# Projecting q ahead of the shift in a transformer layer, and another order of the last slabs of w_o

**Profile.** The page is one execution under the profiler, slowest core; times in us unless marked ns, Lnnn a source line. Parts: engine busy times, 40 slices in busy tenths (PEclk is TensorE's granted clock), DMA queues, the critical chain, the costliest instruction groups (busy, mean ns, idle before and its releaser), DMA issues.

```text
span 1925.2 us, 22607 instructions; the slowest of 8 cores (1918.5 to 1925.2 us)
## 1 busy us (share of the span) xinstructions
PE 1814.2 (94%) x9236; PEld 867.3 (45%) x9236; DVE 411.3 (21%) x776; ACT 330.0 (17%) x668; POOL 121.6 (6%) x149
## 2 busy tenths in 40 slices
PE   2459999999999999997999999999999999999998
PEld 2324554654444444443554444444444444444443
DVE  2312210434152121223651111111111110001024
ACT  4101211753111111002552000000000000001010
POOL 1000000100000000000010000000000000000000
PEclk9668999999999999998999999999999999999999
DMA  9999798778897766975869756876677645546747
GB/s 239 170 171 191 117 166 144 123 121 142 137 163 130 130 110 110 149 160 121 200 132 116 86 58 79 85 82 62 77 88 76 65 64 86 93 74 111 106 115 262
DMA packets 157941, 236.21 MB, mean 123 GB/s; under 512 B 7888, under 2 KB 120592, under 8 KB 153232
## 3 DMA queue, kind: packets, MB, share of 16 engines
q0 software_dynamic: 146080, 181.15, 65.8%
q1 hardware_dynamic: 10608, 45.22, 7.2%
q10 hardware_dynamic: 1152, 8.39, 1.1%
HBM read 394.89 MB, written 21.00 MB: 216 GB/s over the span
## 4 chain that ended last, share of the span: by engine, by line
PE 86%; DMA 13%; issue 1%; DVE 0%; ACT 0%; SPq 0%; POOL 0%; DVEq 0%; ACTq 0%; POOLq 0%
PE bank L626 61%; PE bank L945 16%; DMA big<-w_ada 6%; PE bank L627 4%; DMA big<-w_in 3%; DMA big<-w_o 2%; DMA big<-biasT 1%; PE bank L679 1%; DMA big<-xin 1%; PE bank L893 1%; PE bank L793 1%; PE bank L604 1%; PE bank L619 0%; PE bank L591 0%; PE bank L768 0%
## 5 line engine op out<-in xcount | busy, mean ns | idle before, releaser
L626 PE MATMUL bank<-big 128*128 128x512 bf16 x5818 | 1313.9, 377 | 12.3 <-DMA big<-w_o 9.2
L626 PEld LDWEIGHTS bank<-big 128*128 128x128 bf16 x5818 | 567.9, 98 | 686.8 <-issue 23.6
L945 PE MATMUL bank<-big 128*128 128x512 bf16 x1408 | 304.1, 379 | 0.0
L945 PEld LDWEIGHTS bank<-big 128*128 128x128 bf16 x1408 | 137.8, 98 | 166.1
L1470 DVE TENSOR_TENSOR big<-bank,big 128x512 bf16<-128x512 f32 x88 | 60.9, 692 | 535.6 <-PE bank L627 535.6
L627 PE MATMUL bank<-big 128*128 128x512 bf16 (+1 forms) x422 | 159.1, 377 | 0.0
L1129 ACT ACTIVATE big<-bank 128x512 f32<-128x512 f32 x88 | 52.5, 598 | 541.6 <-PE bank L627 541.6
L1084 ACT ACTIVATE big<-bank 128x512 bf16<-128x512 f32 x64 | 38.2, 597 | 288.6 <-PE bank L627 288.6
L1482 DVE TENSOR_TENSOR big<-bank,big 128x512 f32<-128x512 f32 x32 | 22.1, 691 | 236.6 <-ACT big L1136 228.3
L533 POOL DMA_DIRECT2D big<-w_gate x22 | 25.1, 1143 | 625.6 <-PE bank L627 572.6
L627 PEld LDWEIGHTS bank<-big 128*128 128x128 bf16 x422 | 41.3, 98 | 48.9
(11 more groups left out here) (145 smaller groups left out, 772.7 us busy)
## 6 DMA issues: line engine op xcount, KB each, us to landing
big<-w_ada POOLq DMA_DIRECT2D x24, 2048.0 KB, 18.9
big<-w_in POOLq DMA_DIRECT2D x18, 2048.0 KB, 33.3
big<-w_gate POOLq DMA_DIRECT2D x22, 1024.0 KB, 15.4
big<-w_up POOLq DMA_DIRECT2D x22, 1024.0 KB, 19.6
big<-w_down POOLq DMA_DIRECT2D x14, 1408.0 KB, 11.5
big<-xin SPq DMA_DIRECT2D x18, 1024.0 KB, 11.8
x1s<-big ACTq DMA_DIRECT2D x8, 1024.0 KB, 5.4
big<-x1s SPq DMA_DIRECT2D x8, 1024.0 KB, 11.6
```

The source lines that it names most:

```text
L626: T.matmul(ps, lhsT=lhs(k), rhs=rhs(k), start=(k == 0), stop=False)
L945: mm = T.matmul(ps[:, :], lhsT=actT[t // 4][:, k0 + k, (t % 4) * 128:(t % 4 + 1) * 128], rhs=w[:, k, :], start=(kk == 0 and k == 0), stop= ...
```

**Old kernel.**

| what | before |
|---|---|
| median of 3 runs | 1927.25 us (1926.37 to 2069.23) |
| the profiled execution | 1926.22 us |
| its span, slowest core | 1925.2 us |
| spans of the 8 cores | 1918.5 to 1925.2 us |
| TensorE matmul busy | 1814.2 us, 94% of the span |
| VectorE, ScalarE busy | 411.3 us, 330.0 us |
| granted TensorE clock, 0 to 150 us | 0.73 of full speed |
| TensorE waits to 300 us for w_ada | 37.9 us |
| TensorE wait for w_o | 9.2 us |

**Task.**

```python
def modulation(cvec, w_ada, b_ada):
    m = (jax.nn.silu(cvec) @ w_ada + b_ada)[..., None, :]
    return jnp.split(m, N_MOD, axis=-1)
...
def in_projection(h, P):
    B, N, _ = h.shape
    q, k, v, u, vb, ga, gb = jnp.split(h @ P['w_in'], SPLITS, axis=-1)
...
def merge_branches(o_a, u, vb, ga, gb, P):
    o_b = spatial_gating(jax.nn.gelu(u), jax.nn.gelu(vb), P['ln_v'], P['w_s'], P['b_s'])
    m = jax.nn.sigmoid(ga) * (o_a @ P['w_pa']) + jax.nn.sigmoid(gb) * (o_b @ P['w_pb'])
    return m @ P['w_o']
...
def latent_layer(x, mods, k_ctx, v_ctx, P):
    sh1, sc1, g1, sh2, sc2, g2 = mods
    h = rms_norm(x, P['n_mix_pre']) * (1 + sc1) + sh1
    q, k, v, u, vb, ga, gb = in_projection(h, P)
    o_a = neighbourhood_attention(q, k, v, k_ctx, v_ctx, P['rpb'])
    y = merge_branches(o_a, u, vb, ga, gb, P)
    x = x + g1 * rms_norm(y, P['n_mix_post'])
    return ffn_residual(x, sh2, sc2, g2, P)
```

**Patch.**

- The four slabs of the scale are queued first; three slabs of the shift follow after the second slab of w_in, and the fourth after the first slab of k.
- q is projected from xm, which is hT times the scale alone. Its sixteen results are kept in float32 (qraw).
- The shift, split in two bf16 parts (b1sb), is multiplied by the two q slabs of w_in in 16 short matmuls each (shift_rows). VectorE adds the resulting row, per head and token set, and scales (the loop with QB).
- hT is modulated in place as before, for k and the rest. The first groups of k are computed channel by channel while the shift arrives.
- The halo of x goes to other places and is loaded once the first k slab has landed. The cached keys and values, and the transposes of the cached keys, come later than before.
- The two halves of w_o's fourth slab are queued ahead of its third slab.

```diff
         tmp = [f32(70 * KB + i * 2 * KB, 512) for i in range(3)]
-        junkH = bf(180 * KB, 2048)
+        junkH = bf(108 * KB, 2048)
+        xh = [f32(196 * KB, D), f32(8 * KB, D)]
+        xm = bf(132 * KB, 16 * 1024).rearrange("p (k t) -> p k t", t=1024)
+        qraw = [f32((164 + 2 * i) * KB, 512) for i in (0, 1, 4, 5, 6, 7, 8, 9, 2, 3, 12, 13, 14, 15, 10, 11)]
+        b1sb = bf(206 * KB, 512).rearrange("p (k v) -> p k v", v=32)
         KCa = junk.rearrange("p (t f) -> p t f", f=1024)
...
-        ADA_FIRST = [(m, s) for s in range(4) for m in (1, 0)]
+        ADA_FIRST = [(m, s) for m in (1, 0) for s in range(4)]
...
         for ms in ADA_FIRST[:2]:
             slab_ada(*ms)
         slab_in(0)
-        for ms in ADA_FIRST[2:]:
+        for ms in ADA_FIRST[2:4]:
             slab_ada(*ms)
         slab_in(512)
+        for ms in ADA_FIRST[4:7]:
+            slab_ada(*ms)
         def slab_bias(*hs):
             for h in hs:
                 slab(("bias", h), (biasT_d[h], 0, 1, NBIAS))
 
         for c0 in range(1024, 3072, 512):
-            slab_in(c0)
+            if c0 != 1536:
+                slab_in(c0)
+            if c0 == 1024:
+                slab_ada(*ADA_FIRST[7])
+                slab_in(1536)
             if c0 == 2560:
                 slab_bias(2)
...
-        for cb in range(3):
-            slab_o(cb)
+        slab_o(0)
+        slab_o(1)
         slab(("wo", 3), (runs(w_o[3, 0:2]), 0, 8, 512))
         slab(("wo", 4), (runs(w_o[3, 2:4]), 0, 8, 512))
+        slab_o(2)
...
+        at_start = {("ada", 1, 0): 34, ("ada", 1, 1): 50, ("ada", 1, 2): 18, ("ada", 1, 3): 34, ("win", 512): 50,
+                    ("ada", 0, 0): 18, ("ada", 0, 1): 34, ("ada", 0, 2): 18, ("win", 1024): 34, ("ada", 0, 3): 18, ("win", 1536): 18, ("ada", 2, 0): 50}
         for key, _ in SLABS:
             if key == ("win", 0):
                 put(key, 116, "win0")
+            elif key in at_start:
+                i = ring.index(at_start[key])
+                put(key, ring[i], f"ring{i}", ring[i])
             elif key[0] == "bias":
...
-            sp.wait_ge(PLACE[("ada", 0, 3)][1], "landed", ("ada", 0, 3))
+            sp.wait_ge(PLACE[("win", 1024)][1], "landed", ("win", 1024))
             for t in range(2):
-                S.dma_start(out=xg[1][:, t, :], in_=xin[1024 + t * 128:1152 + t * 128, :]).then_inc(
-                    *tick(f"xg1{t}", "x", 2, t, n=16))
+                S.dma_start(out=xh[t], in_=xin[1024 + t * 128:1152 + t * 128, :]).then_inc(*tick(f"xg1{t}", "x", 2, t, n=16))
...
-                if key == ("win", 512):
+                if key == ("ada", 0, 3):
 
                     ckv = ck_d.rearrange("(t p) f -> p t f", p=128)
                     pool.wait_ge("act", "xsq", 1, 3)
                     G.dma_start(out=KCa, in_=ckv[:, 0:2, :]).then_inc(*tick("kc_a", "in", n=16))
                     G.dma_start(out=KCb, in_=ckv[:, 2:4, :]).then_inc(*tick("kc_b", "in", n=16))
...
-                    pool.wait_ge("pe", "slab", ("win", 0))
+                if key == ("ada", 2, 1):
+
+                    pool.wait_ge("pe", "xT", 2, 7)
+                    pool.wait_ge("dve", "qf", 7)
                     for t in range(4):
...
+            def shift_rows(i, w):
+
+                n = 20 + i
+                ps = bank(0, "dve", "ada", n)
+                for r in range(4):
+                    for q in range(4):
+                        mm = T.matmul(ps[32 * q:32 * q + 32, :], lhsT=b1sb[:, 4 * q + r, :], rhs=w[:, 4 * q + r, :],
+                                      start=(r == 0), stop=(r == 3))
+                mm.then_inc(*tick("pe", "ada", n))
+                slab_done(("win", 512 * i))
                 small.append((n, sel))
...
             def channels(s):
                 for k in range(4 * s, 4 * s + 4):
                     for (j, tb), ps in first.items():
-                        pe.wait_ge("dve", "mod", tb, k)
-                        mm = T.matmul(ps[:, :], lhsT=w[:, k, j * 128:(j + 1) * 128], rhs=hT[:, k, tb * 512:(tb + 1) * 512],
+                        pe.wait_ge("dve", "xm", tb, k)
+                        mm = T.matmul(ps[:, :], lhsT=w[:, k, j * 128:(j + 1) * 128], rhs=xm[:, k, tb * 512:(tb + 1) * 512],
                                       start=(k == 0), stop=(k == 15))
                         if k == 15:
                             mm.then_inc(*tick("pe", "q", j, tb))
 
             channels(0)
-            for s in range(1, 4):
-                for ms in ADA_FIRST[2 * s:2 * s + 2]:
-                    ada(*ms)
+            channels(1)
+            for s in (2, 3):
+                ada(1, s)
+                ada_small()
+                channels(s)
+
+            win0 = w
+            win512, = slab_in_use(("win", 512))
+            for h in range(3, NH):
+                w = (win0, win512)[h // 4]
+                j = h % 4
+                for tb in range(2):
+                    e = "dve" if tb == 0 else either()
+                    EV[("q", h, tb)] = e
+                    ps = bank(next_bank(b6), e, "q", h, tb)
+                    mm_group(ps[:, :], lambda k: w[:, k, j * 128:(j + 1) * 128],
+                             lambda k: xm[:, k, tb * 512:(tb + 1) * 512], 16, "q", h, tb)
                     ada_small()
-                channels(s)
-
-            for si, c0 in enumerate(range(0, 3072, 512)):
+                if h in (4, 6, 7):
+                    ada(0, (4, 6, 7).index(h))
+            ada_small()
+
+            wk, = slab_in_use(("win", 1024))
+            k_first = {}
+            for j in range(4):
+                e = EV[("k", j, 1)] = either()
+                k_first[("k", j, 1)] = bank(next_bank(b6), e, "k", j, 1)
+            for t in range(2):
+                k_first[("kp", 0, t)] = bank(next_bank(b6), "dve", "kp", 0, t)
+
+            def k_channels(s):
+                for k in range(4 * s, 4 * s + 4):
+                    for (kind, a, b), ps in k_first.items():
+                        pe.wait_ge("dve", "mod", 1 if kind == "k" else 0, k)
+                        if kind == "k":
+                            lhs, rhs = wk[:, k, a * 128:(a + 1) * 128], hT[:, k, 512:1024]
+                        else:
+                            lhs, rhs = hT[:, k, b * 128:(b + 1) * 128], wk[:, k, :]
+                        mm = T.matmul(ps[:, :], lhsT=lhs, rhs=rhs, start=(k == 0), stop=(k == 15))
+                        if k == 15:
+                            mm.then_inc(*tick("pe", kind, a, b))
+
+            for s in range(3):
+                k_channels(s)
+            ada(0, 3)
+            ada_small()
+            pe.wait_ge("dve", "b1", 3)
+            shift_rows(1, win512)
+            k_channels(3)
+            ada_small()
+            shift_rows(0, win0)
+
...
+                if c0 == 1024:
+                    for t in range(2, 4):
+                        ps = bank(next_bank(b6), "dve", "kp", 0, t)
+                        mm_group(ps[:, :], lambda k: hT[:, k, t * 128:(t + 1) * 128], lambda k: w[:, k, :], 16, "kp", 0, t)
+                        ada_small()
+                    halo_transposes()
+                    pe.wait_ge("act", "mod", 2, 13)
+                    pe.wait_ge("dve", "mod", 2, 15)
+                    for h in range(4):
+                        e = either()
+                        EV[("k", h, 2)] = e
+                        ps = bank(next_bank(b6), e, "k", h, 2)
+                        mm_group(ps[:, 0:256], lambda k: w[:, k, h * 128:(h + 1) * 128], lambda k: hTH[:, k, :], 16, "k", h, 2)
+                    k_turns(0)
                 elif c0 < 2048:
                     cs = (c0 - 1024) // 512
                     for t in range(4):
...
                                         scalar1=A1[:, c, 1:2], scalar2=B1[:, c, 1:2], op0=ALU.mult, op1=ALU.add).then_inc(
                             *tick("dve", "mod", 2, c))
 
+            def scaled(s):
+                dve.wait_ge("dve", "A1", s, 1)
+                for c in range(4 * s, 4 * s + 4):
+                    for g in range(2):
+                        dve.wait_ge("act" if c % 2 == 0 else "dve", "xT", g, c)
+                        V.tensor_scalar(out=xm[:, c, g * 512:(g + 1) * 512], in0=hT[:, c, g * 512:(g + 1) * 512],
+                                        scalar1=A1[:, c, g:g + 1], scalar2=None, op0=ALU.mult).then_inc(*tick("dve", "xm", g, c))
+
+            def shift_parts(s):
+
+                dve.wait_ge("dve", "adaT", ADA_NO[(0, s)])
+                k = slice(4 * s, 4 * s + 4)
+                V.tensor_copy(out=b1sb[:, k, 0:2], in_=B1[:, k, :]).then_inc(*tick("dve", "b1hi", s))
+                dve.wait_ge("dve", "b1hi", s)
+                V.tensor_tensor(out=b1sb[:, k, 2:4], in0=B1[:, k, :], in1=b1sb[:, k, 0:2], op=ALU.subtract).then_inc(*tick("dve", "b1", s))
+
+            def q_raw(h):
+                for tb in range(2):
+                    if EV[("q", h, tb)] == "dve":
+                        dve.wait_ge("pe", "q", h, tb)
```

(136 more changed lines are left out.)

113 lines of the change are left out of this document (22 added, 91 removed).

**Outcome.** Faster: a run takes 0.66% less time than it did.

| what | before | after |
|---|---|---|
| median | 1927.79 us (4 runs) | 1915.72 us (4 runs) |
| ratio of the runs compared | 1 | 0.9934, 95% interval 0.9919 to 0.9949 |
| the profiled execution | 1926.22 us | 1915.92 us |
| its span, slowest core | 1925.2 us (core 3) | 1914.9 us (core 2) |
| spans of the 8 cores | 1918.5 to 1925.2 us | 1899.5 to 1914.9 us |

The kernel became 12.7 us faster (0.0066 of 1927.79), where 29 us were forecast. Executions in which the cores of a whole die were slowed, in both kernels, are left out of the ratio, and so it gives 12.7 us where the medians of all runs differ by 12.1.

The account below looks back on a forecast made before the run. The prediction took the weight queue as the bound up to about 150 us, then TensorE; after the change the queue still bounds the q part. 1927 less 18 (q part) and 11.5 (w_o) gave 1898 us, likely 1884 to 1911.

Parts of the forecast that it names:

- q can end near 146 us instead of 192.5: At q: with the four shift slabs out of the way, the last scale slab lands near 95 us.
- The first k slab is about the tenth, near 156 us: Weight queue after q: the first k slab lands near 156 us, by a pitch of about 12 us per slab.
- near 213 us: After the first k slab: the gate's first quarter lands then, behind fourteen slabs' worth and the halo.
- TensorE would be ready near 205 us and waits: After the first k slab: TensorE is ready for the gate's first quarter before it lands near 213 us.
- hides in that slack: While TensorE waits for the gate's slabs: 32 short matmuls, two more small rounds and 16 VectorE adds are covered.
- Against 234.9 us this part gives about 18 us: Part at q: gain against the old end of the first k slab, with the queue still the bound.
- w_o: the wait of 9.2 us and the slow group, 11.5 us: At w_o: third slab queued last lands near 872 us, before TensorE asks; wait and slow group (5.71 instead of 3.40) return.
- The sum: Whole kernel: 1927 less 18 for the part at q and 11.5 at w_o, giving 1898 us.

**Why the prediction was wrong.**

The main cause of the measured 12.7 us is the order of w_o's last pieces: made alone in the kernel before, it gave 8.7 us (ratio 0.9955, 0.9939 to 0.9970). The rest, about 4 us, is a difference between two measured ratios and uncertain by about as much; in the traces of the slowest cores the part at q leads by 3.2 us at the start of attention. It was not shown as a gain by itself: with the old order of w_o's pieces put back in the changed kernel, it took 1935.3 us where the kernel before took 1924.7, and in its traced execution one pair of cores ran some 120 us at a granted clock of 0.81 and ended at 1929.9 and 1934.3 us, the six others at 1908.5 to 1916.3.

Those 3.2 us are what is left of a lead of 47 us that TensorE has at the end of q. The lead is given back in two places. From the end of q to the end of the first k slab it falls to 11.4 us: TensorE takes 78.3 us there instead of 42.4. It is idle for 20.8 of them, 9.1 until the k slab lands, 1.8 for the last shift slab and 9.5 behind VectorE, and busy for 15.1 us more than before, with added rounds and a mean granted clock of 0.83 instead of 1.00. At the first v slab it falls to 3.2 us: every core waits there, 3.6 to 7.8 us, and the group behind the wait takes 4.9 to 6.3 us instead of 3.40. With the cached values not loaded, which stand ahead of that slab, the wait was gone, and the kernel took 1903.8 us where the change took 1912.8 on the same chip.

- "q can end near 146 us instead of 192.5": right. It ended at 145.3 us. With the four shift slabs out of its way TensorE needs only the scale.
- "The first k slab is about the tenth, near 156 us": right, 157.4 us. One slab follows another by about 11.7 to 12 us (slabs were queued at 84.2 and 95.9 us in the changed kernel, at 97.4 and 109.2 before), and that is 4.2 MB of float32 read in that time, 350 to 358 GB/s for each core. The profile's own column, about 170 GB/s in such stretches, is near the 2.1 MB written as bf16 in that time (175 to 179). The Trainium skill, "HBM Reference", section Specifications, gives about 358 GB/s for each of two cores that share a stack; the trace agrees.
- The first quarter of the gate's slabs lands "near 213 us", "TensorE would be ready near 205 us and waits", and the extra work "hides in that slack": this is where the failure begins. The slab was queued at 183.5 us, and nothing waited for it. TensorE came to it only at 220.6 us, 63.2 us after the first k slab had landed, where the prediction left 49 (156 to 205). So there was no slack. The rounds for the shift in that stretch (one slab of w_ada, 32 short matmuls, three small rounds) took 8.7 us of TensorE, which the sum had at nothing, and TensorE followed VectorE: from 177 to 222 us it was busy for 36 of 45 us. The granted clock was 0.81 on average there, between the levels of 1.2 and 2.4 GHz: the first group of the halo's keys, behind waits of 3.0 and 2.0 us, took 3.36 us, the third 1.80. The wait of 3.04 us before a transpose of the halo came from VectorE, idle for 3.36 us until a store of a key tile, 10.1 us from issue to landing, gave back its buffer. With one more buffer that wait was gone and the first k slab ended some 3 to 6 us earlier, on another chip. With that buffer and the cached values later as well, beside the change on one chip, it ended 1.7 to 4.9 us earlier and the kernel was no faster that these runs can tell (ratios 0.9923 and 0.9932).
- "Against 234.9 us this part gives about 18 us": this is the step that failed, the term of the sum that was too large. It gave 11.4 us at the end of the first k slab, for the reason just told, and 3.2 us at the start of attention on the slowest core. The prediction took over from the kernel before that TensorE runs on nearly without a gap from there. But the weights have three places in the ring, and the next slab can be queued only when the first k slab gives up its place. The transfers slacken at that point (share 0.40 from 210 to 222 us in the change), and then a slab of w_ada, the cached values, a bias table and the v slab are queued together, 5.6 MB. The v slab lands 41.2 us after it was queued, at 267 us, while TensorE wants it at 260 us. In the kernel before it stood behind 1 MB less, with 36.4 us from its queueing at 235.7 us to its use, of which TensorE waited 0.7 us: it was just in time, and the lead had no room there. The cached values had been queued at 165.5 us. The queue was full then (share 1.03 from 165 to 190 us), but it had room behind them (0.70 from 192 to 236 us) while TensorE had work.
- That the bytes ahead of the slab are the point, and not their order alone, was shown in two ways. Queued behind the first v slab, the cached values left at most 0.8 us of wait there on the cores at full clock, and waits of 2.5 to 6.6 us appeared ahead of the second. With them left out, no core waited at the first and four waited 0.6 to 1.4 us at the second, and the time fell by 9.1 us. Some 5 us of that were there before w_o; the rest appeared at w_o as a shorter wait, for a reason that stays open.
- "w_o: the wait of 9.2 us and the slow group, 11.5 us": right in the mechanism, too large. The third piece was queued at 851.2 us and landed near 875.2, 24 us later and not 18 as the prediction took. The new order also brings the wait forward: TensorE takes the pieces in the order of their numbers, so that it asks for the third one group, 3.4 us, earlier than for the fourth. So 2.3 to 2.9 us of wait stay on four cores, the slowest among them. The part alone gave 8.7 us.
- The sum was worked out from one core. The cores lay within 6.7 us of each other before and within 15.4 us after, as some lose more at the v slab and at w_o than others; the time is that of the one that loses most.

**What to carry to other kernels.**

When work is moved ahead of a transfer, TensorE's lead is worth only what the queue can follow: add up the bytes that must land before each later stage, with everything that the change has moved behind that point, and see when each place in the ring comes free. Count the added rounds on TensorE at their measured length, unless a wait is sure to cover them. A load that stood in slack time before and stands ahead of a needed slab after is a cost, even if its own reader never waits for it. Where all cores do the same, forecast the core that loses most.

**What the runs showed of the hardware.**

- A third level of TensorE's clock. In six of ten executions with the cached values queued behind the first v slab, and in five of six of the changed kernel with the old order of w_o's pieces, one or more pairs of neighbouring cores (0 and 1, 2 and 3, and so on) ended some 20 us late at a lower mean clock. In the two that were traced they had a granted clock of 0.81 from 220 us at the latest until 345 us, shortly before attention began near 350 us; groups of the 128x512 form took 4.11 us instead of 3.40. Between 345 and 350 us the clock went back to 1.00. The kernel before showed nothing of this in its compared executions. The Trainium skill, "TensorE: Matmul & The Clock Gate", Part 1, tells of a peak-current limiter at 13/16 of the clock for a whole die when three of its cores run dense matmuls. The level agrees with 0.81; its reach does not: here other pairs of the same die stayed at 0.97 to 1.00 in the same stretch, and dense matmuls on all eight cores ran at 1.00 for over 1,000 us. What sets it off was not tried.
- The price of a wait in clock cannot be read from its length alone. Behind waits of 3.6 to 7.8 us at the first v slab the next group took 4.9 to 6.3 us instead of 3.40 in the changed kernel. At w_o, in the same execution, it took 5.00 and 4.92 us on the cores that had waited 2.30 and 2.42 us, and 3.40 us on those that had waited 2.66 and 2.92. The slowest core was one of these, so that there the change gave back the slow group of the w_o stall in full, although it left some of the wait.
